# First attention: three separate cycles of PSUM banks in place of one cycle of eight

**Trace summary.** The page is one execution under the profiler, slowest core; times in us unless marked ns, Lnnn a source line. Parts: engine busy times, 40 slices in busy tenths (PEclk is TensorE's granted clock), DMA queues, the critical chain, the costliest instruction groups (busy, mean ns, idle before and its releaser), DMA issues. The chain is left out here.

```text
span 3364.2 us, 54075 instructions
## 1 busy us (share of the span) xinstructions
PE 3226.9 (96%) x22344; PEld 2662.4 (79%) x22344; DVE 1637.7 (49%) x2646; ACT 1336.8 (40%) x2079; POOL 968.0 (29%) x610
## 2 busy tenths in 40 slices
PE   7998999999999899999999989899999999899998
PEld 6776887888778678888887869888887768888887
DVE  6796444222359744430303674544444566453453
ACT  5657333323355642331325362343324353343322
POOL 4335002444343610134343341331102341141100
PEclk9999999999999899999999999999999999999999
DMA  4201322222221022222232100212223200212221
GB/s 160 76 25 55 106 93 89 100 97 95 97 90 61 2 107 101 95 89 100 101 127 82 59 1 4 101 63 97 91 100 105 75 1 4 77 51 100 100 91 72
DMA packets 63902, 264.32 MB, mean 79 GB/s; under 512 B 17472, under 2 KB 32192, under 8 KB 35008
## 3 DMA queue, kind: packets, MB, share of 16 engines
q1 hardware_dynamic: 63680, 261.12, 22.4%
HBM read 259.01 MB, written 2.10 MB: 78 GB/s over the span
## 5 line engine op out<-in xcount | busy, mean ns | idle before, releaser
L1626 POOL TENSOR_TENSOR w_lo_f<-raw_f,w_hi_f 128x2048 fp32r<-128x2048 f32 x60 | 276.2, 4603 | 399.0 <-ACT w_hi_f L401 399.0
L413 PE MATMUL ps<-u_hi,w_hi_d 128*128 128x512 f32 (+1 forms) x768 | 290.7, 379 | 7.6 <-POOL u_lo L3108 5.4
L414 PE MATMUL ps<-u_lo,w_hi_d 128*128 128x512 f32 (+1 forms) x768 | 286.8, 373 | 0.0
L415 PE MATMUL ps<-u_hi,w_lo_d 128*128 128x512 f32 (+1 forms) x768 | 286.8, 373 | 0.0
L401 ACT ACTIVATE w_hi_f<-raw_f 128x2048 fp32r<-128x2048 f32 x64 | 122.0, 1909 | 256.5 <-PE ps L415 244.0
L413 PE MATMUL ps<-hid_hi,w_hi_f 128*128 128x512 f32 x512 | 199.2, 389 | 0.0
L414 PE MATMUL ps<-hid_lo,w_hi_f 128*128 128x512 f32 x512 | 199.2, 389 | 0.0
L415 PE MATMUL ps<-hid_hi,w_lo_f 128*128 128x512 f32 x512 | 199.2, 389 | 0.0
L728 POOL TENSOR_TENSOR w_lo_a<-raw_a,w_hi_a 128x2048 fp32r<-128x2048 f32 x28 | 129.0, 4609 | 193.2 <-ACT w_hi_a L711 193.1
L413 PE MATMUL ps<-u_hi,w_hi_f 128*128 128x512 f32 x448 | 174.7, 390 | 0.2
L413 PEld LDWEIGHTS ps<-u_hi,w_hi_d 128*128 128x128 f32 x768 | 145.9, 190 | 36.1 <-POOL u_lo L3108 7.1
(11 more groups left out here) (488 smaller groups left out, 8398.0 us busy)
## 6 DMA issues: line engine op xcount, KB each, us to landing
raw_d<-in_w SPq DMA_DIRECT2D x70, 1024.0 KB, 4.8
raw_f<-in_w SPq DMA_DIRECT2D x64, 1024.0 KB, 4.8
raw_c<-in_w SPq DMA_DIRECT2D x40, 1088.0 KB, 5.0
raw_a<-in_w SPq DMA_DIRECT2D x22, 1024.0 KB, 4.9
raw_p<-in_w SPq DMA_DIRECT2D x22, 1024.0 KB, 4.8
raw_a<-in_w SPq DMA_DIRECT2D x18, 512.0 KB, 5.0
wo_raw<-in_w SPq DMA_DIRECT2D x4, 1024.0 KB, 5.9
h<-in_x SPq DMA_DIRECT2D x8, 256.0 KB, 5.3
```

What stands on the lines that cost most here:

```text
L413: nc.tensor.matmul(out, w_hi, x_hi, start=start, stop=False)
L414: nc.tensor.matmul(out, w_hi, x_lo, start=False, stop=False)
L415: return nc.tensor.matmul(out, w_lo, x_hi, start=False, stop=stop)
L1626: nc.gpsimd.tensor_tensor(WF[2][:, k % 2, :], WF[0][:, k % 2, :], WF[1][:, k % 2, :].bitcast(F32), ALU.subtract).then_inc(S["w_lo"], 1)
```

**Timings so far.**

- time, median of 3 (lowest to highest): 3371.71 us (3371.22 to 3372.12)
- the profiled execution: time, span: 3366.49 us, 3364.2 us
- TensorE busy over the span: 3226.9 us (96%)
- VectorE, ScalarE, GpSimd busy: 1637.7 (49%), 1336.8 (40%), 968.0 us (29%)
- first attention, layer 1 and layer 2 (first to last copy of turned weights): from about 226 us, and up to about 1198 us

**Task.**

```python
for l in range(DEPTH):                       # DEPTH = 2
    u = rmsnorm(h, attn_norm[l])
    h = h + hybrid_mixer(u, ...)             # three attentions, gated and merged
    u = rmsnorm(h, mlp_norm[l])
    h = h + square(relu(u @ w_up[l])) @ w_down[l]

# hybrid_mixer, after the projections, for each head and each block of 128 queries:
#  A: 6 heads, one key head, only the 128 keys that an index score picks
#  B: 4 heads x 3 groups: windows of keys at a stride of 1, 4 and 16, joined by their softmax weights
#  C: 8 heads, 2 key heads, the last 128 keys and one sink logit
logits = where(mask, q @ k.T * HEAD_DIM**-0.5, -inf)
p = softmax(logits)
o = p @ v
```

**Change tried.** In the first attention the one cycle of eight banks becomes three kinds of cycles: logits go round in banks 0 to 3, the turned weights of the first half are always in bank 4 and those of the second half always in bank 5, and the outputs take turns in banks 6 and 7. No instruction that computes is added, removed or moved in its engine's order; what differs is the bank that a job uses, and so the read that TensorE waits for ahead of it.

```diff
     def __init__(self, start=0, count=8):
-        self.fills, self.at, self.next, self.count = [start] * 8, {}, 0, count
+        self.fills, self.at, self.next, self.count, self.turns = [start] * 8, {}, 0, count, {}
...
+    def plan_in(self, banks, name):
+
+        n = self.turns.get(banks, 0)
+        self.turns[banks] = n + 1
+        b = banks[n % len(banks)]
+        self.fills[b] += 1
+        self.at[name] = (b, self.fills[b], 0)
...
             jobs = Banks()
+            LOGIT_BANKS, HALF_BANKS, OUT_BANKS = (0, 1, 2, 3), ((4,), (5,)), (6, 7)
             for s0, s1, s2, s3, s4 in steps():
                 if s0 is not None:
                     for part in range(2 if units[s0][0] == "B" else 1):
                         for e in range(2):
-                            jobs.plan(("logits", s0, part, e))
+                            jobs.plan_in(LOGIT_BANKS, ("logits", s0, part, e))
                 if s2 is not None:
                     for q in range(2):
-                        jobs.plan(("pt", s2, q))
+                        jobs.plan_in(HALF_BANKS[q], ("pt", s2, q))
                 if s3 is not None:
-                    jobs.plan(("o", s3))
+                    jobs.plan_in(OUT_BANKS, ("o", s3))
```

**Estimate beforehand.** It took no engine as full in the attention stages: the engines bound each other in a loop. Gains of 4.5 and 0.5 us made 5 us a layer, 10 us for both: 3371.7 - 10 = 3361.7, said as 3362 us, range 3350 to 3372.

**Effect.** Run time stayed within half a per cent, up by 0.23%.

The kernel after takes 3379.16 us (median of 12 executions, 3378.29 to 3383.47), beside 3371.47 us before (12 executions, 3369.13 to 3375.27): a ratio of 1.0023, 95% interval 1.0016 to 1.0031, so about 7.7 us slower.

The account below looks back on a forecast made before the run.

Parts of the forecast that it names:

- The path: Attention stages: TensorE waits behind VectorE's late `o_lo`, 5.7 us ahead of C logits and 5.4 us ahead of turns, one layer.
- the 4.5 us in a layer: C logits: most of VectorE's 5.6 us wait for them should go; 4.5 us kept, by estimate.
- the exchange at the turns: Turns: a wait for ScalarE's copy of the unit before replaces that for `o_lo`; 0.5 of 5.4 us counted as gain.
- The strongest way to the other side: 72 turns: ties to the copy just before hold each 0.1 to 0.2 us longer, about 3380 us; slower given 0.09.

**Why the prediction was wrong.**

It said 3362 us, 10 us faster, in a range of 3350 to 3372; the kernel after takes 3379.16 us, 7.7 us slower. The main cause is the single bank for each half of the turned weights: a turn has to stand until the unit before has been copied out. That wait alone, put into the kernel before with nothing else changed, made it slower by a ratio of 1.0021 (1.0012 to 1.0030), 3378.50 us beside 3372.05 us. The single banks alone, with logits and outputs in a cycle of six banks, took 3376.59 us beside 3370.78 us. In what follows a stage is one layer's attention, its head goes from the first logits to the third of the eight B units, its middle from the fifth to the eighth, and its end from there to the last product with the values.

- The path was read rightly up to a point: TensorE does stand behind VectorE's late `o_lo` before the change, 11.1 us in the first attention stage, and the change takes these waits away.
- The first step that failed is the 4.5 us in a layer that were to come back from them, by way of VectorE getting the logits of C units sooner. VectorE's wait for C logits did fall, from 5.6 to 1.8 us in the first stage, but its waits for B and A logits rose by 2.1 and 1.7 us, and the sum stayed at 9.1 us. A kernel that sets only the outputs apart, and so removes the waits for `o_lo` without the tie of the halves, took 3370.83 us beside 3370.78 us. TensorE came to its turns sooner and waited 7.5 us there for GpSimd's scaling, where it had waited 2.5. The middle took 67.4 to 69.4 us in both stages together in all kernels that were run. So the waits that the change removes were slack. Which latency of the loop holds the middle was not tried.
- The second step that failed is the exchange at the turns, counted as a gain of 0.5 us in a layer since one copy ended at 269.37 us and the turn began at 269.44. That one place was taken for all 36 units. After the change a turn stood up to 1.4 us for ScalarE's copy, 7.6 us in 9 waits in the first stage. By the profiles the cost that stays lies at the head and the end of a stage: with that wait alone in the kernel before, each stage took 2.1 to 2.5 us more at its head and 1.5 to 1.6 us more at its end, where no logits are left to run meanwhile; in the changed kernel two turns at the end of the second stage stand 0.85 and 0.60 us for a copy.
- The strongest way to the other side, that the single banks tie every turn to the copy just before it, with a time of about 3380 us, was the right mechanism. Its price was laid out wrongly, as 0.1 to 0.2 us on each of the 72 turns: in the profiles the middle of the stages does not grow, the head and the end do.
- The cycle of four for logits was given no price. It holds back the first logits of a stage, which eight banks let run ahead. As a wait added alone to the kernel before, it cost a ratio of 1.0013 (1.0004 to 1.0022), 3376.82 us beside 3372.05 us. The share of each of the two in the 7.7 us is open, since they do not add up; and where the time of this one lies is open too, since a kernel with the same cycle of four for logits, and the other jobs together in the other four banks, had heads of 18.2 and 18.5 us, against 17.7 and 18.0 before. The turns' wait is the larger: added to the kernel with only the outputs apart it took 3379.91 us or more in every execution, the logits' wait 3378.80 us or less.
- TensorE's granted clock is not what makes the difference at the head and the end. At 0.72 the heads took 18.0 us (the second stage of before) and 18.2 and 18.1 us (only the outputs apart), at 0.74 to 0.77 with either wait 19.5 to 20.3 us. At 1.00 the ends took 20.7 to 21.4 us without the turns' wait, and 21.7 to 22.4 us with it. The clock adds to the times in other places: from the third to the fifth B unit the two stages together took 48.8 us after and 46.7 before, and there stages of all kernels took 22.7 to 23.2 us at 0.98 to 1.00 and 23.6 us or more below.

The Trainium skill says in "Perfetto Trace Analysis", section "Optimizing Tensor Performance" under "Matmuls", that independent matmul groups should rotate through different PSUM banks, so that the evacuation of one overlaps the matmuls of the next. The traces here agree: at the end of the second stage, with one bank for each half, a turn stood 0.85 us for the copy of the unit before, where the cycle of eight let the same turn start at 1194.41 us, ahead of that copy at 1194.56.

**What to carry to other kernels.**

When banks are regrouped, list for every kind of job which read it waits for now and which it will wait for, and look at the shortest cycle first: a cycle of one has no overlap between filling and reading. A wait counts as a gain only if the engine that it delays then finds its next input ready; if the other engines of the loop are as late, it turns into another wait. Price the head and the end of a pipeline apart from its middle, since a tie that costs nothing in the steady part can cost microseconds where there is no other work to fill the gap.

**What the runs showed of the hardware.**

The granted clock of equal work differs between the two stages of one execution. In the kernel before, the head of a stage ran at 0.90 in the first layer and 0.72 in the second, and 24 equal short matmuls in it took 1.10 us and 1.84 us (the lower of the two levels is 1.2 of 2.4 GHz); yet the heads took 17.7 and 18.0 us. In the kernel with only the outputs apart the heads ran at 0.72 in both layers, though no wait of TensorE in them, behind the first logits, was longer than 0.4 us. So the lower clock there does not need the waits of a microsecond and more that the change brings.
